# An 8-core two-layer trunk kernel: new order of norm halves, SwiGLU rows and weight splits between the mixer's output product and the wide FFN groups, three low halves on GpSimd

**Profiler page.** How to read it: one execution, slowest core, us unless ns; L and a number is a source line. 1 busy time by engine, 2 the same in 40 slices (tenths; PEclk the granted TensorE clock), 3 DMA queues, 4 the chain that set the end, 5 groups by cost and what they waited for, 6 DMA issues and landing times.

```text
span 729.1 us, 10851 instructions; the slowest of 8 cores (712.8 to 729.1 us)
## 1 busy us (share of the span) xinstructions
PE 688.2 (94%) x3418; PEld 552.4 (76%) x3418; DVE 455.5 (62%) x590; ACT 357.1 (49%) x521; POOL 151.2 (21%) x107
## 2 busy tenths in 40 slices
PE   6999999999999999999977999999999789899995
PEld 4677878887787778887754999889977677777774
DVE  3541387764520578747855487677675345899994
ACT  4541365546242656545524354554345644666860
POOL 0055520000254500001130000000005621244440
PEclk9999999999999999999988999999999769999999
DMA  7971389724441422256488397556617556799960
GB/s 222 276 194 46 117 133 156 182 89 125 141 151 45 131 75 85 72 178 205 160 212 283 104 310 250 189 194 219 222 59 189 214 190 219 226 273 323 366 252 29
DMA packets 35735, 129.54 MB, mean 178 GB/s; under 512 B 4080, under 2 KB 4288, under 8 KB 35680
## 3 DMA queue, kind: packets, MB, share of 16 engines
q1 hardware_dynamic: 32256, 116.73, 47.4%
q0 software_dynamic: 3008, 11.62, 9.7%
q10 hardware_dynamic: 416, 0.50, 0.2%
HBM read 124.50 MB, written 4.33 MB: 177 GB/s over the span
## 4 chain that ended last, share of the span: by engine, by line
PE 81%; DMA 6%; DVE 5%; ACT 3%; issue 3%; DVEq 0%; SPq 0%; ACTq 0%
PE bank L568 15%; PE bank L570 15%; PE bank L569 15%; PE bank L1383 8%; DMA raw<-in_weights 5%; PE bank L1486 4%; PE bank L1487 4%; PE bank L1488 4%; PE bank L1384 4%; DVE WL L539 3%; ACT WH L530 2%; PE bank L786 2%; PE bank L645 2%; DMA R<-in_weights 1%; PE bank L790 1%
## 5 line engine op out<-in xcount | busy, mean ns | idle before, releaser
L539 DVE TENSOR_TENSOR WL<-raw,WH 128x1024 fp32r<-128x1024 f32 x142 | 183.0, 1332 | 70.4 <-ACT WH L530 70.2
L530 ACT ACTIVATE WH<-raw 128x1024 fp32r<-128x1024 f32 x157 | 157.3, 1050 | 25.6 <-DMA raw<-in_weights 22.3
L568 PE MATMUL bank<-WH,XB 128*128 128x512 f32 (+1 forms) x280 | 113.0, 403 | 7.9 <-DVE WL L539 6.4
L570 PE MATMUL bank<-WH,XB 128*128 128x512 f32 (+1 forms) x280 | 110.1, 393 | 0.0
L569 PE MATMUL bank<-WL,XB 128*128 128x512 f32 (+1 forms) x280 | 110.1, 393 | 0.0
L568 PE MATMUL bank<-WH,XRH 128*128 128x512 f32 x224 | 90.3, 403 | 0.6 <-DVE WL L539 0.6
L569 PE MATMUL bank<-WL,XRH 128*128 128x512 f32 x224 | 88.8, 397 | 0.0
L570 PE MATMUL bank<-WH,XRL 128*128 128x512 f32 x224 | 88.8, 396 | 0.0
L539 DVE TENSOR_TENSOR XRL<-raw,XRH 128x1024 fp32r<-128x1024 f32 x28 | 37.6, 1348 | 80.9 <-ACT XRH L530 80.9
L1383 PE MATMUL bank<-XB,WH 128*128 128x416 f32 x288 | 87.3, 368 | 0.0
L1384 PE MATMUL bank<-XB,WL 128*128 128x208 f32 x288 | 74.3, 258 | 0.0
(11 more groups left out here) (213 smaller groups left out, 1091.1 us busy)
## 6 DMA issues: line engine op xcount, KB each, us to landing
raw<-in_weights SPq DMA_DIRECT2D x157, 512.0 KB, 5.7
raw<-in_hist SPq DMA_DIRECT2D x28, 512.0 KB, 5.3
bias_raw<-in_weights SPq DMA_DIRECT2D x15, 512.0 KB, 12.4
out_raw<-in_weights SPq DMA_DIRECT2D x8, 512.0 KB, 12.3
bias_scratch<-AO POOLq DMA_DIRECT2D x1, 3712.0 KB, 41.6
R<-in_weights SPq DMA_DIRECT2D x6, 512.0 KB, 10.8
side_raw<-in_weights SPq DMA_DIRECT2D x6, 512.0 KB, 12.0
gainB<-in_ln_gain POOLq DMA_DIRECT2D x4, 512.0 KB, 5.9
```

The lines of the kernel that those rows point to most:

```text
L530: nc.scalar.activation(hi, raw_of(u), ACT.Copy).then_inc(hi_done, 1)
L539: nc.vector.tensor_tensor(lo, raw_of(u), hi.bitcast(F32), ALU.subtract)\
L568: nc.tensor.matmul(to, sh, wh, start=one, stop=False)
L570: m = nc.tensor.matmul(to, sl, wh, start=False, stop=end)
```

**Timings so far.**

| | us |
|---|---|
| time, median of 3 runs | 730.11 (727.82 to 731.28) |
| span of the profiled execution (core 1, the slowest) | 729.1 |
| spans of the eight cores in it | 712.8 to 729.1 |
| PE busy, of the span | 688.2 (94%) |
| DVE busy | 455.5 (62%) |
| ACT busy | 357.1 (49%) |
| POOL busy | 151.2 (21%) |
| PE on the chain that ended last | 81% |
| DMA on that chain | 6% |

**Task.**

```python
h = concat([meta_tokens, x])                      # 16 + 1024 rows of 1024
for layer in range(2):                            # layer 0: HGRN2 mixer, layer 1: windowed attention
    mix = hgrn2_mixer(h, w_in_a, ...) if layer == 0 else swa_sink_mixer(h, w_q_b, k_sh, v_sh, ...)
    h = layer_norm(ALPHA * h + mix, ln_gain[layer, 0], ln_bias[layer, 0])
    h = layer_norm(ALPHA * h + swiglu(h, w_ffn_in[layer], w_ffn_out[layer]), ln_gain[layer, 1], ln_bias[layer, 1])
    if layer == 0:
        k_sh, v_sh = split(h @ w_kv)

def swiglu(x, w_in, w_out):
    gate, up = split(x @ w_in, 2)
    return (silu(gate) * up) @ w_out              # width 2816
```

**Change tried.** Units are split at new points, in the same order of units. A new table, `POOL_FIRST`, gives the low halves of three of them (the first unit of FFN group 0, of group 1, and the third input unit of group 2) to GpSimd. The second half of the output product's split now comes ahead of the first norm half of tile 0 on VectorE; the table load for Silu comes before it on ScalarE. The four layer-0 steps are written out: the output units of group 0 are split at ("rows", 2) and ("rows", 3), those of group 1 at ("first", 0), and later units around the hidden splits. On GpSimd, the loads of the next norm's gain and bias, and the gather of the attention's bias behind them, come after all the ("first", n) points. Nothing in the products or in TensorE's queue changes.

```diff
--- before.py
+++ after.py
@@ -266,10 +266,16 @@
     return earlier[-1] if earlier else None
 
 
+POOL_FIRST = [0, 0, 0, 0, 1, 0, 0, 0, 1, 0, 0, 0, 0, 0, 0, 0, 0, 0, 1, 0, 0, 0, 0, 0, 0]
+
+
 def lo_on_gpsimd(u):
 
     if u[0] == "ob":
         return True
+    first = WEIGHT_NO[u] - WEIGHT_NO[("oa", 0, 2)] if u[0] in ("oa", "in", "out") else -1
+    if 0 <= first < len(POOL_FIRST):
+        return POOL_FIRST[first] > 0
     if u[0] not in ("in", "out") or u[1] == 0:
         return False
     n = WEIGHT_NO[u] - WEIGHT_NO[("in", 1, 0, 0)]
@@ -293,18 +299,22 @@
             for t in tiles:
                 after((part, g, t), 2 if (part, g, t) == ("i", NG - 1, I_TILES[-1]) or part == "f" and t == F_TILES[-1]
                       else None)
-    after(("oa", 0, 0, 0), 4)
+    after(("oa", 0, 0, 0), 5)
     after(("oa", 1, 0, 0), 3)
-    after(("oa", 1, 1, 0), 1)
+    after(("oa", 1, 1, 0), 2)
     for n, name in enumerate([("oa", 0, 0, 1), ("oa", 0, 0, 1), ("oa", 0, 1, 1), ("oa", 0, 1, 1)]):
         points.append((("rows", n), DONE[name], 1))
-    after(("oa", 1, 1, 1), 4)
+    reach = [DONE[name] for name in (("oa", 1, 1, 1), ("oa", 1, 1, 1), ("in", 0, 0, 0), ("in", 0, 0, 0), ("in", 0, 1, 0),
+                                     ("in", 0, 0, 1), ("in", 0, 0, 1), ("in", 0, 1, 1))]
+    for n, most in enumerate([2, 0, 2, 1, 1, 1, 3, 1]):
+        points.append((("first", n), reach[n], most))
 
     def ffn(layer, after_turn, after_in):
         for s, (j, t) in enumerate(STEPS[layer]):
-            if s > 0:
+            if layer == 1 and s > 0:
                 points.append((("turn", layer, j, t), DONE[("in", layer, j, t)] - 2, after_turn))
-            after(("in", layer, j, t), 6 if layer == 0 and s < 3 else after_in)
+            if layer == 1:
+                after(("in", layer, j, t), after_in)
         if layer == 0:
             for j in WIDE:
                 points.append((("wide", j), DONE[("out", 0, *OUTS_AFTER[j][-1])], 1 if j == FG - 1 else 7))
@@ -1252,23 +1262,21 @@
             split_hi(act, ("oa", 1, 0, 0))
             out_split_scalar(act, NG - 1, [0])
             split_hi(act, ("oa", 1, 1, 0))
+            nc.scalar.activation(set_row[0:1, 0:1], tiny[0:1, 0:1], ACT.Silu)
+
             out_split_scalar(act, NG - 1, [1])
-            split_hi(act, ("rows", 0))
-            split_hi(act, ("rows", 1))
-            nc.scalar.activation(set_row[0:1, 0:1], tiny[0:1, 0:1], ACT.Silu)
-
         def out_a_vector(dve):
             split_lo(dve, ("oa", 0, 0, 0))
             out_vector(dve, NG - 1)
             out_split_vector(dve, NG - 1, [0])
             split_lo(dve, ("oa", 1, 0, 0))
+            split_lo(dve, ("oa", 1, 1, 0))
+
+
+
+            out_split_vector(dve, NG - 1, [1])
             dve.wait_ge(r_load, 32)
             norm_half(dve, 0, 0, 0)
-            out_split_vector(dve, NG - 1, [1])
-            split_lo(dve, ("oa", 1, 1, 0))
-
-
-
         n_chain = [[sem(f"n{i}_chain{t}") for t in range(2 if i < 2 else 1)] for i in range(4)]
         n_rs = [[sem(f"n{i}_rs{t}") for t in range(2 if i < 2 else 1)] for i in range(4)]
         n_y = [[sem(f"n{i}_y{t}") for t in range(2 if i < 2 else 1)] for i in range(4)]
@@ -1291,12 +1299,16 @@
 
         def norm_stats(dve, i, t, between=None, parts=(0, 1)):
 
-            c = n_chain[i][t]
-            st = stat[0:ROWS[t], t, :]
             for f in parts:
                 norm_half(dve, i, t, f)
                 if between and f == 0:
                     between()
+            norm_total(dve, i, t)
+
+        def norm_total(dve, i, t):
+
+            c = n_chain[i][t]
+            st = stat[0:ROWS[t], t, :]
             dve.wait_ge(c, 4)
             nc.vector.bn_aggr(st[:, 12:14], st[:, 0:12]).then_inc(c, 1)
             dve.wait_ge(c, 5)
...
@@ -1548,25 +1563,47 @@
                 src = bank[2 + s % 2][:, 0:2 * P].rearrange("p (k c) -> p k c", c=P)[:, :, 0:n]
                 nc.scalar.activation(HH[s % 2][:, :, 0:n], src, ACT.Copy).then_inc(f_hhi[layer], 1)
 
-            for s, (j, t) in enumerate(steps):
+            def silu(s):
+                j, t = steps[s]
                 n = ROWS[t]
-                if j == 0:
-                    norm_scalar(act, norm, t, ACC[t])
-                    if layer == 0 and t == 0:
-                        split_hi(act, ("rows", 2))
-                        split_hi(act, ("rows", 3))
-                        split_hi(act, ("oa", 1, 1, 1))
-                    if layer == 1:
-                        split_hi(act, ("ob", 1, 1))
-                if s > 0:
-                    hidden(s - 1)
-                    split_hi(act, ("turn", layer, j, t))
                 act.wait_ge(gemm, DONE[("in", layer, j, t)])
                 if s >= 2:
                     act.wait_ge(f_hid[layer], s - 1)
                 nc.scalar.activation(G[s % 2][0:n, :], bank[s % 2][0:n, 0:FW], ACT.Silu).then_inc(f_silu[layer], 1)
-                split_hi(act, ("in", layer, j, t))
-            hidden(len(steps) - 1)
+
+            if layer == 0:
+                split_hi(act, ("rows", 0))
+                split_hi(act, ("rows", 1))
+                norm_scalar(act, 0, 0, ACC[0])
+                split_hi(act, ("rows", 2))
+                split_hi(act, ("rows", 3))
+                split_hi(act, ("first", 0))
+                split_hi(act, ("first", 1))
+                silu(0)
+                split_hi(act, ("first", 2))
+                split_hi(act, ("first", 3))
+                hidden(0)
+                silu(1)
+                split_hi(act, ("first", 4))
+                norm_scalar(act, 0, 1, ACC[1])
+                hidden(1)
+                silu(2)
+                split_hi(act, ("first", 5))
+                split_hi(act, ("first", 6))
+                hidden(2)
+                silu(3)
+                hidden(3)
+                split_hi(act, ("first", 7))
+            else:
+                norm_scalar(act, norm, 0, ACC[0])
+                split_hi(act, ("ob", 1, 1))
+                for s, (j, t) in enumerate(steps):
+                    if s > 0:
+                        hidden(s - 1)
+                        split_hi(act, ("turn", layer, j, t))
+                    silu(s)
+                    split_hi(act, ("in", layer, j, t))
+                hidden(len(steps) - 1)
             if layer == 0:
                 for j in WIDE:
                     wide_scalar(act, j)
@@ -1585,48 +1622,60 @@
                 nc.vector.tensor_tensor(HL[s % 2][:, :, 0:n], src, HH[s % 2][:, :, 0:n].bitcast(F32), ALU.subtract)\
                     .then_inc(f_hlo[layer], 1)
 
-            last = len(steps) - 1
-            for s, (j, t) in enumerate(steps):
-                n = ROWS[t]
-                if j == 0:
-                    if t == 0:
-
-                        norm_stats(dve, norm, 0, between=(lambda: split_lo(dve, ("ob", 0, 1))) if layer == 1 else None,
-                                   parts=(0, 1) if layer == 1 else (1,))
-                        norm_rows(dve, norm, 0)
-                        if layer == 0:
-                            split_lo(dve, ("rows", 0))
-                    norm_split_vector(dve, norm, t, ACC[t])
-                    if t == 1:
-
-                        split_lo(dve, ("in", 0, 0, 0))
-                        split_lo(dve, ("in", 0, 1, 0))
-                    if layer == 0 and t == 0:
-                        split_lo(dve, ("rows", 1))
-                        norm_stats(dve, norm, 1)
-                        split_lo(dve, ("rows", 2))
-                    if layer == 1:
-                        split_lo(dve, ("norm", 2))
-                if s > 0:
-                    hidden(s - 1)
-                if layer == 0 and s == 1:
-
-                    split_lo(dve, ("oa", 1, 1, 1))
-                if s > 0:
-                    split_lo(dve, ("turn", layer, j, t))
+            def product_of(s):
+                n = ROWS[steps[s][1]]
                 dve.wait_ge(f_silu[layer], s + 1)
                 if s >= 2:
                     dve.wait_ge(f_htr[layer], s - 1)
                 nc.vector.tensor_tensor(HB[s % 2][0:n, :], bank[s % 2][0:n, FW:2 * FW], G[s % 2][0:n, :], ALU.mult)\
                     .then_inc(f_hid[layer], 1)
-                if layer == 0 and s == 0:
-                    split_lo(dve, ("rows", 3))
-                    norm_rows(dve, norm, 1)
-                if layer == 1 and s == 0:
-                    split_lo(dve, ("ob", 1, 1))
-                if layer == 1 or s > 1:
+
+            if layer == 0:
+                norm_half(dve, 0, 0, 1)
+                norm_total(dve, 0, 0)
+                norm_rows(dve, 0, 0)
+                split_lo(dve, ("rows", 0))
+                norm_split_half(dve, 0, 0, ACC[0], 0)
+                split_lo(dve, ("rows", 1))
+                norm_split_half(dve, 0, 0, ACC[0], 1)
+                norm_half(dve, 0, 1, 0)
+                norm_half(dve, 0, 1, 1)
+                norm_total(dve, 0, 1)
+                split_lo(dve, ("rows", 2))
```

(60 more changed lines are left out.)

**Outcome.** The edit saved 1.5% of the run time.

| | before | after |
|---|---|---|
| time, median | 730.69 us (727.82 to 733.72) | 719.54 us (718.05 to 720.38) |
| ratio | | 0.985 (0.980 to 0.989) |
| span of the profiled execution | 729.1 us, core 1 | 718.8 us, core 5 (its time: 720.38 us) |
| start of the first wide product, median of the 8 cores | 397.1 us (393.0 to 402.4) | 386.8 us (385.8 to 388.8) |
| from there to the end, by core | 317.8 to 328.4 us | 317.9 to 330.6 us |

The start of the first wide product is the first start of `bank<-XB,WH`, of 128x416, on each core. It measures what the changed stretch gave, apart from what happens later.

A forecast was written before the change was run, and what follows sets the result against it. TensorE was taken to bound the stretch, starved twice on core 1: 5.3 + 5.2 us idle and 2.5 + 2.0 us of clock, 15.0 us. Taking 13.5 gave 730.1 - 13.5 = 716.6 us, range 709 to 725.

The forecast's parts named there:

- the two holes bound the stretch, and would close: TensorE on core 1, 367 to 373 and 392 to 398 us: 5.3 + 5.2 us idle, 2.5 + 2.0 us of clock.
- The smaller hole that the forecast left before an output product: Where the hidden split waits behind three or four ScalarE copies, a smaller hole was likely to stay; no size given.
- splitting the output units ahead of the first SwiGLU row would close the first hole: First hole, 5.3 us idle on core 1: early splits avoid VectorE's queue behind side tile normalisation and hidden split.
- the time won would travel to the end: From 410 to 520 us TensorE was always busy before, so time won in the stretch should reach the end.
- The sum of 15.0 us, of which 13.5 were taken: Idle and clock loss of both holes on core 1, which sets the end; 13.5 of 15.0 us expected won.
- the hidden splits would stand in front of weights that land late: Second hole: a ScalarE split sat 4.35 us for its weight; hidden splits now go ahead of late weights.
- three low halves on GpSimd would help by freeing VectorE and raw buffers: Changed stretch: three low halves leave VectorE, each a raw buffer freed for the next load; no separate size.
- the gather would start about 12 us later, and that this closes the second hole: GpSimd passes eight split points before the bias gather, issued at 367.95 before; about 12 us later, behind four rows.
- The feared collision of the late gather with the first wide groups: Delayed gather meets first wide groups' loads: two old-size holes, one more before third row's product; 735 us, slower 0.04.

**Why the forecast held, and which of its steps failed.**

**The main cause.** TensorE had stood still twice in this stretch, before the first of FFN groups 0 and 1's four output products (the first hole, 4.4 to 5.4 us on the eight cores) and before the third (the second hole, 0.4 to 5.2 us). The change made the kernel 11.2 us faster (730.69 to 719.54 us, ratio 0.985) because the weight splits run two units further ahead of the work between them. Two more units are split during the mixer's output product, before the first normalisation; so each raw buffer is freed and loaded again earlier, and the low halves of FFN group 0's output units are done before the first hidden split. The two loads ahead of the first hidden copy were issued at 361.9 and 363.7 us before (core 1) and at 355.6 and 357.3 us after (core 5), the four ahead of the third from 371.1 us before and from 362.4 us after. With the two units put back, all other orders kept and the bias gather issued early, the kernel took 732.1 us; with the advance and the same early gather it took 719.1 us. The advance closes both holes: the two weights ahead of the first hidden copy no longer keep ScalarE waiting (4.15 and 0.87 us before on the slowest core, none after on any core), and the four ahead of the third no longer wait either. It is also what makes an early gather harmless: on core 1 of the kernel with the advance and the early gather two of those four loads went out before the gather (360.9 and 362.9 against 367.1 us), where on core 1 of the kernel before all four went out after it and took 12 to 19 us to land.

Two things stay open. In the change the gather is late as well, and the change without the advance alone was not run. The kernel before with only the gather late took 725.7 us, so beside a late gather the advance may be worth only about 6 us (an estimate, 725.7 less 719.5) of the 13 us that it is worth beside an early one. And the advance was not tried in the kernel before: the new orders give nothing without it, but whether it needs some of them is not shown.

**That the two holes bound the stretch, and would close: right.** TensorE is busy for 34.00 of the 34 us from 366 to 400 us on every core, at a clock of 1.00. The smaller hole that the forecast left before an output product, and for which it took 13.5 of 15.0 us, did not come.

**That splitting the output units ahead of the first SwiGLU row would close the first hole: right, but only part of the mechanism was named.** The forecast had the hole end on VectorE's low halves, queued behind the side tile's normalisation and the hidden subtract. So they were, but in front of them VectorE had waited 3.20 us for ScalarE's hidden copy, which stood behind two late weights (core 1). With that copy moved ahead of the two weights in the kernel before, 2.13 us of the hole stayed, and this is what the low halves alone cost. The rest closed because the same advance made the weights land earlier, which the forecast expected only from the halves on GpSimd.

**That the time won would travel to the end: right.** The first wide product starts 10.3 us earlier by the median of the cores, and the time fell by 11.2 us.

**The sum of 15.0 us, of which 13.5 were taken: too large.** It was read on one core, the slowest, as if that core alone set the end. Core 1's first wide product did start 16.1 us earlier (402.4 to 386.3 us) and its span fell by 20.8 us (729.1 to 708.3 us), but the median core had only 10.3 us to win in the stretch, and core 5's span fell by 2.0 us (720.8 to 718.8 us). The second hole in particular was 5.2 us on core 1 and 2.0 us by the median. Another core now ends last: core 5 starts the first wide product within 1.1 us of core 6 (388.2 and 387.1 us) and ends 13.8 us later. Most of what lies between them is the clock in the attention. Windows of core 5, then core 6, of the changed kernel:

```profile
540.00:565.00 25.00, 17.78 (x94) 12.83 (x92) 9.30 (x14) 15.28 (x39) 17.24 (x8) 0.90 0.89 252
565.00:600.00 35.00, 32.08 (x152) 27.14 (x153) 10.32 (x19) 14.56 (x33) 9.43 (x4) 0.68 0.41 151
```

```profile
540.00:565.00 25.00, 19.29 (x116) 14.51 (x116) 10.28 (x17) 16.81 (x41) 19.56 (x8) 1.00 0.79 247
565.00:600.00 35.00, 30.34 (x175) 25.37 (x175) 20.21 (x32) 18.91 (x37) 8.08 (x4) 1.00 0.66 226
```

From 565 to 600 us core 5 has a clock of 0.68 and core 6 of 1.00; 0.32 of 35 us is 11.2 us, an estimate of what it costs core 5. The change did not bring this: in the kernel before five of the eight cores read 0.73 or 0.74 from 565 to 610 us. One wait ahead of it was 5.2 us on core 5 and 3.2 us on core 6. Why it is longer on some cores was not tried. A small part of the gain was given back too: the waits before a product of the side tile and before the first transposes grew from 0.25 to 1.25 us together.

**That the hidden splits would stand in front of weights that land late: wrong where the holes were.** In ScalarE's queue two weight copies stand ahead of the first hidden copy and four ahead of the third, in both kernels. The weights land earlier; the order is the same. Only the fourth hidden copy was moved ahead of weight copies, and before its product neither kernel has a hole. Moving the first hidden copy ahead of the two weights in the kernel before cut the first wait to 2.13 us on every core, and the time stayed (731.3 us), since the second grew to 6.6 us.

**That three low halves on GpSimd would help by freeing VectorE and raw buffers: wrong.** With them back on VectorE the kernel took 720.3 us, the same ratio of 0.985. VectorE's subtract beside GpSimd's took 3.42 us where it takes 1.21 us alone, so VectorE lost 2.2 us there for the 2.4 us that its own subtracts of two such units take.

**That the gather would start about 12 us later, and that this closes the second hole: the time is right, the effect is not needed in this change, though it is real in the kernel before.** On core 1 it started 12.4 us later (367.95 to 380.36 us). Moved late in the kernel before, alone, it closed that hole on all cores and gave 725.7 us (ratio 0.994); put early again in the changed kernel it cost nothing (719.1 us). Together with the moved hidden copy it brought the kernel before to 721.2 us. Hence the advance and the delay are two ways to the same end at the second hole, and either sufficed where it was tried. The loads of the next norm's gain and bias, 1 MB in all, moved together with the gather in each of these runs, so how much is due to them is not known.

The feared collision of the late gather with the first wide groups did not come: at a DMA share of 0.96 from 388 to 400 us TensorE was still busy for all 12 us, and it was busy for all of the 110 us behind that on each core.

**What to carry to other kernels.**

When an in-order queue stands still for a weight, ask first when that weight's load could be issued: freeing its buffer one or two units earlier, in a stretch that has room, can do more than a new order of the queue (13 us here with the gather early, against none for the new orders without it). Close all holes of a stretch together: one closed alone can reappear two products later (5 to 2.1 us at the first, 2.0 to 6.6 us at the second, time unchanged). On eight cores, price a hole by the median of the cores as well as on the slowest, and look at what the next slowest core ends with.

**What the runs showed of the hardware.**

A VectorE subtract with both inputs in SBUF and a GpSimd one ran one after the other and not side by side. VectorE's began at 342.21 us, 0.68 us after GpSimd's, and ended 1.08 us after it (345.63 and 344.55 us), close to its own 1.21 us. GpSimd's took 3.02 us there, and 2.41 us where it began alone. The Trainium skill's page "SBUF — State Buffer" (section "SBUF: two separate sides") says that the port pair which VectorE and GpSimd share is an exclusive lock, held for the whole instruction, for a VectorE operation with two inputs in SBUF against a GpSimd one that reads SBUF; the trace agrees.

In the kernel before with the first hidden copy moved ahead and the gather late, a wait of only 2.13 us, the same on all cores, was followed by a lower granted clock (0.73 to 0.89 over 6 us) on six cores and by none on two. In this case a hole of that size cost clock on some cores and not on others.

Loads of 512 KB beside a gather of 1.6 MB and two other 512 KB loads took 18.7 us (median) to land, instead of 5.3 us with all of these issued later.
